# Float32 expert passes on 96 rows, in blocks of 32 and four column groups

**Profile.** The page is one execution under the profiler, slowest core; times in us unless marked ns, Lnnn a source line. Parts: engine busy times, 40 slices in busy tenths (PEclk is TensorE's granted clock), DMA queues, the critical chain, the costliest instruction groups (busy, mean ns, idle before and its releaser), DMA issues.

```text
span 1647.4 us, 19599 instructions
## 1 busy us (share of the span) xinstructions
PE 1590.0 (97%) x7508; PEld 1265.0 (77%) x7508; DVE 1264.1 (77%) x1701; ACT 899.4 (55%) x1033; POOL 31.4 (2%) x45
## 2 busy tenths in 40 slices
PE   5999999989999999998999999999999999999997
PEld 2785657868888788785698888888888888888885
DVE  2945474698787765773768998899888989888897
ACT  3423473322222222345557777777777777777785
POOL 1000000000000000000000000000000000000200
PEclk8999999999999999999999999999999999999999
DMA  9224521363446553232047999999999999999993
GB/s 384 105 77 154 226 103 37 132 238 135 179 153 231 204 199 134 100 126 96 0 165 292 379 368 356 347 393 372 380 357 366 378 362 382 358 379 367 375 419 126
DMA packets 57587, 409.21 MB, mean 248 GB/s; under 512 B 6622, under 2 KB 6654, under 8 KB 10384
## 3 DMA queue, kind: packets, MB, share of 16 engines
q1 hardware_dynamic: 53712, 387.47, 61.6%
q0 software_dynamic: 3776, 20.41, 3.2%
HBM read 403.13 MB, written 4.72 MB: 248 GB/s over the span
## 4 chain that ended last, share of the span: by engine, by line
PE 81%; DVE 11%; ACT 4%; issue 2%; DMA 2%; SPq 0%; DVEq 0%; ACTq 0%
PE PS L465 22%; PE PS L467 22%; PE PS L466 21%; DVE w_lo L1718 2%; DVE w_lo L2395 2%; PE PS L762 2%; PE PS L784 2%; DMA arena<-in_ada 2%; DVE arena L1731 1%; DVE XT L2086 1%; PE PS L1055 1%; PE PS L809 1%; PE PS L475 1%; PE PS L796 1%; DVE arena L1855 1%
## 5 line engine op out<-in xcount | busy, mean ns | idle before, releaser
L2395 DVE TENSOR_TENSOR w_lo<-arena,w_hi 128x2048 fp32r<-128x2048 f32 (+1 forms) x136 | 302.5, 2229 | 38.7 <-ACT w_hi L1582 35.3
L2395 DVE TENSOR_TENSOR w_lo<-raw,w_hi 128x2048 fp32r<-128x2048 f32 (+1 forms) x133 | 295.7, 2227 | 35.1 <-ACT w_hi L1582 32.2
L1582 ACT CAST w_hi<-arena 128x2048 fp32r<-128x2048 f32 x132 | 252.7, 1918 | 39.4 <-PE PS L467 38.9
L1582 ACT CAST w_hi<-raw 128x2048 fp32r<-128x2048 f32 x129 | 247.1, 1918 | 39.4 <-PE PS L467 39.1
L465 PE MATMUL PS<-hT_hi,w_hi 128*128 128x512 f32 (+1 forms) x576 | 215.0, 373 | 5.8 <-DVE arena L2143 3.2
L466 PE MATMUL PS<-hT_lo,w_hi 128*128 128x512 f32 (+1 forms) x576 | 212.9, 370 | 0.0
L467 PE MATMUL PS<-hT_hi,w_lo 128*128 128x512 f32 (+1 forms) x576 | 212.9, 370 | 0.0
L465 PE MATMUL PS<-w_hi,hT_hi 128*128 128x512 f32 (+1 forms) x448 | 178.6, 399 | 1.2 <-DVE w_lo L1718 0.7
L467 PE MATMUL PS<-w_hi,hT_lo 128*128 128x512 f32 (+1 forms) x448 | 174.3, 389 | 0.0
L466 PE MATMUL PS<-w_lo,hT_hi 128*128 128x512 f32 (+1 forms) x448 | 173.6, 387 | 0.0
L1718 DVE TENSOR_TENSOR w_lo<-raw,w_hi 128x2048 fp32r<-128x2048 f32 (+1 forms) x54 | 122.4, 2267 | 24.1 <-ACT w_hi L1181 23.9
(11 more groups left out here) (341 smaller groups left out, 2487.3 us busy)
## 6 DMA issues: line engine op xcount, KB each, us to landing
raw<-in_moe SPq DMA_DIRECT2D x132, 1024.0 KB, 7.5
arena<-in_moe SPq DMA_DIRECT2D x132, 1024.0 KB, 7.3
raw<-in_ffn SPq DMA_DIRECT2D x33, 1024.0 KB, 4.8
raw<-in_dot SPq DMA_DIRECT2D x28, 1024.0 KB, 4.9
raw<-in_ada SPq DMA_DIRECT2D x17, 1024.0 KB, 7.1
raw<-in_out SPq DMA_DIRECT2D x8, 1024.0 KB, 4.8
raw<-in_inb SPq DMA_DIRECT2D x8, 960.0 KB, 4.7
raw<-in_ina SPq DMA_DIRECT2D x5, 1024.0 KB, 5.0
```

Source lines behind the costliest of these rows:

```text
L1582: nc.scalar.copy(w_hi[:, x_slot(j), :], x_raw(n)).then_inc(x_hi, 1)
L2395: last = v.tensor_tensor(w_lo[:, x_slot(j), q], x_raw(NGR * (i % 2) + j)[:, q], w_hi[:, x_slot(j), q].bitcast(F32), ALU.subtract)
```

**Timings so far.**

- median of three runs: 1649.25 us
- the profiled execution, its own time: 1649.25 us
- its span in the profile: 1647.4 us
- TensorE busy: 1590.0 us (97%)
- VectorE busy: 1264.1 us (77%)
- ScalarE busy: 899.4 us (55%)
- chain of waits that ended last, TensorE's share: 81%
- read from memory: 403.13 MB

**Computes.**

```python
def swiglu(h, wg, wu, wd):
    return (jax.nn.silu(h @ wg) * (h @ wu)) @ wd          # wg, wu: 1024 x 2816, wd: 2816 x 1024

def moe_swiglu(h, w_router, wg, wu, wd):
    logits = (h @ w_router).astype(F32)
    top_val, top_idx = lax.top_k(logits, TOP_K)           # TOP_K = 2 of N_EXPERTS = 8
    gates = jax.nn.softmax(top_val, axis=-1)
    comb = jnp.sum(jax.nn.one_hot(top_idx, N_EXPERTS, dtype=F32) * gates[..., None], axis=-2)
    out = jnp.zeros(h.shape, F32)
    for e in range(N_EXPERTS):
        out = out + comb[..., e:e + 1] * swiglu(h, wg[e], wu[e], wd[e]).astype(F32)
    return out.astype(h.dtype)
```

**Change tried.** An expert's block has 96 rows in place of 128, as three blocks of 32. The weights are used as they arrive, in float32, with no high and low parts. The 32 rows of one block are held in one of TensorE's four groups of 32 columns, and the four groups take four different stretches of the weights' columns. Gate and up weights come in three parts of 1024, 1024 and 768 features, with 512 (in the last part 384) moved columns a product; the down products move 256. VectorE turns the middle features in squares of 32. The buffers for incoming tiles grow from six to eleven; the five new ones lie where the halves lay, beside the gathered tokens of every other pair of experts. Up to six further passes, in pairs, take an expert's rows beyond 96 and beyond 192.

```diff
-XRING = 2 * RING
-SLOTS = NE + 4
+CAP = 96
+BLK = CAP // 32
+PARTS = (1024, 1024, 768)
+XRING = 11
+SLOTS = NE + 6
 COLS = SLOTS
...
+        tokens_even = wide[:, 2 * RING - 1, :].rearrange("p (k c) -> p k c", c=256)
+        tokens_odd = XT[:, 0:4, :].rearrange("p a (b c) -> p (a b) c", c=256)
+
+        f_turned = XT[:, 4:8, :].rearrange("p a c -> p (a c)")[:, 0:1536].rearrange("p (n t c) -> p n t c", n=2, c=256)
+
+        def tokens_of(m):
+
+            return tokens_odd if m % 2 else tokens_even
 
...
+        def y_part(t):
+
+            return PS[:, 4 + t // 2, 256 * (t % 2):256 * (t % 2) + 256]
 
...
+        stream = []
+        for first, n in ((0, NE), (NE, 2), (NE + 2, 2), (NE + 4, 2)):
+            steps = [(i, b) for i in range(first, first + n) for b in range(len(PARTS))]
+            for now, last in zip(steps + [None], [None] + steps):
+                if now:
+                    stream += [now + ("gu", k) for k in range(KD)]
+                if last:
+                    stream += [last + ("d", k) for k in range(PARTS[last[1]] // 256)]
+        used_after = {x: n + 1 for n, x in enumerate(stream)}
...
+                        mm(spread_bank(i, tt, n), pickT[0:CAP, of, P * tt:P * tt + P],
+                           gated[0:CAP, 512 * n:512 * n + 512], start=True, stop=True).then_inc(x_z, 1)
+
+            def expert_granule(*x):
+
+                n = used_after[x] - 1
+                eng.wait_ge(x_full[n % XRING], 16 * (n // XRING + 1))
+                return x_raw(n)
+
+            def gate_up(i, b):
+
+                x = tokens_of(i // 2)
+                n = PARTS[b] // 2
+                if b == 0 and i in LAST:
+                    eng.wait_ge(x_late, 4 * (i - NE) + 4)
+                    eng.wait_ge(x_sq, 2 * (i - NE) + 4)
+                if b == 0:
+                    eng.wait_ge(x_tokens, 4 * (i // 2) + 4)
+                for k in range(KD):
+                    w = expert_granule(i, b, "gu", k)
+                    for t in range(BLK):
+                        part = BLK * (len(PARTS) * i + b) + t
+                        if k == 0 and part >= BLK:
+                            eng.wait_ge(x_h, part - BLK + 1)
+                        own = slice(P * (i % 2) + 32 * t, P * (i % 2) + 32 * t + 32)
+                        for c in range(4):
+                            last = mm(PS[32 * c:32 * c + 32, t, 0:n], x[:, k, own], w[:, n * c:n * c + n], start=k == 0,
+                                      stop=k == KD - 1)
+                        if k == KD - 1 and t < BLK - 1:
+                            last.then_inc(x_bank, 1)
                     last.then_inc(x_used, 1)
...
-                def down(s, fs=(0, 1)):
-                    j = fpos[("d", s, 0)]
-                    hi, lo = granule_of(j)
-                    eng.wait_ge(x_tlo, FC * i + s + 1)
-                    if s == 0 and 0 < i < NE:
-                        eng.wait_ge(x_kept, 2 * i)
-                    elif s == 0 and i:
-                        eng.wait_ge(x_yg, 2 * (i - NE) + 2)
-                    for f in fs:
-                        a = slice(P * f, P * f + P)
-                        for n in range(2):
-                            cs = slice(1024 * f + 512 * n, 1024 * f + 512 * n + 512)
-                            last = split3(PS[:, 4 + n, :], f_hi[:, s % 2, a], f_lo[:, s % 2, a], hi[:, cs], lo[:, cs],
-                                          s == 0 and f == 0, s == FC - 1 and f == 1)
-                    if fs[-1]:
-                        last.then_inc(x_used, 1)
...
+            def down(i, b):
+
+                part = len(PARTS) * i + b
+                f = f_turned[:, part % 2, :, :]
+                for t in range(BLK):
+                    eng.wait_ge(x_turned, BLK * part + t + 1)
+                if b == 0 and 0 < i < NE:
+                    eng.wait_ge(x_kept, 2 * i)
+                elif b == 0 and i:
+                    eng.wait_ge(x_yg, 2 * (i - NE) + 2)
+                for k in range(PARTS[b] // 256):
+                    w = expert_granule(i, b, "d", k)
+                    for kk in range(2):
+                        first = b == 0 and k == 0 and kk == 0
+                        for t in range(BLK):
+                            for q in range(4):
+                                at = 1024 * kk + 256 * q
+                                last = mm(y_part(t)[32 * q:32 * q + 32, :], f[:, t, 64 * k + 32 * kk:64 * k + 32 * kk + 32],
+                                          w[:, at:at + 256], start=first and t % 2 == 0,
+                                          stop=b == len(PARTS) - 1 and k == PARTS[b] // 256 - 1 and kk == 1,
+                                          skip_group_check=True)
+                    last.then_inc(x_used, 1)
...
+                for i in range(first, first + n):
+                    for b in range(len(PARTS)):
+                        gate_up(i, b)
+                        beside(i, 2 * b)
+                        if b:
+                            down(i, b - 1)
+                        elif i > first:
+                            down(i - 1, len(PARTS) - 1)
+                        beside(i, 2 * b + 1)
+                down(first + n - 1, len(PARTS) - 1)
...
-            def high(i, j):
-
-                eng.wait_ge(x_used, NGR * i + j + 1 - RING)
-                n = NGR * (i % 2) + j
-                eng.wait_ge(x_full[n % XRING], 16 * (FC * (i // 2) + n // XRING + 1))
-                nc.scalar.copy(w_hi[:, x_slot(j), :], x_raw(n)).then_inc(x_hi, 1)
-
...
+            def expert_passes(first, n):
+
+                for i in range(first, first + n):
+                    for b in range(len(PARTS)):
+                        w = PARTS[b] // 4
+                        for t in range(BLK):
+                            part = BLK * (len(PARTS) * i + b) + t
+                            if t < BLK - 1:
+                                eng.wait_ge(x_bank, (BLK - 1) * (len(PARTS) * i + b) + t + 1)
+                            else:
+                                eng.wait_ge(x_used, used_after[i, b, "gu", KD - 1])
+                            if part > 1:
+                                eng.wait_ge(x_h, part - 1)
+                            act(sg[:, part % 2, 0:w], PS[:, t, w:2 * w], ACT.Silu).then_inc(x_silu, 1)
...
+            def gate_y(i):
+
+                eng.wait_ge(x_used, used_after[i - 1, 2, "d", 2])
                 if i > NE:
                     eng.wait_ge(x_z, 4 * (i - NE))
                     eng.wait_ge(x_out, (i - NE) // 2 * 2 + 2 if i % 2 else i - NE)
                 else:
                     eng.wait_ge(x_base, 6)
+                for n in range(2):
+                    for q in (2 * n, 2 * n + 1):
+                        a, c = slice(32 * q, 32 * q + 32), slice(256 * q, 256 * q + 256)
+                        for t in range(BLK):
+                            last = v.tensor_tensor(gated[32 * t:32 * t + 32, c], y_part(t)[a, :], gbf[a, c], ALU.mult)
+                    last.then_inc(x_yg, 1)
...
-            def low(i, j, halves=(0, 1)):
-                eng.wait_ge(x_hi, NGR * i + j + 1)
-                q = slice(1024 * halves[0], 1024 * halves[-1] + 1024)
-                last = v.tensor_tensor(w_lo[:, x_slot(j), q], x_raw(NGR * (i % 2) + j)[:, q],
-                                       w_hi[:, x_slot(j), q].bitcast(F32), ALU.subtract)
-                if halves[-1]:
-                    last.then_inc(x_lo, 1)
...
+            def expert_passes(first, n):
+
+                for i in range(first, first + n):
+                    for b in range(len(PARTS)):
+                        w = PARTS[b] // 4
+                        for t in range(BLK):
+                            part = BLK * (len(PARTS) * i + b) + t
+                            eng.wait_ge(x_silu, part + 1)
+                            if part > 1:
+                                eng.wait_ge(x_turned, part - 1)
+                            v.tensor_tensor(hh[:, part % 2, 0:w], PS[:, t, 0:w], sg[:, part % 2, 0:w], ALU.mult).then_inc(x_h, 1)
+                            eng.wait_ge(x_h, part + 1)
+                            v.transpose(f_turned[:, part // BLK % 2, t, 0:w], hh[:, part % 2, 0:w]).then_inc(x_turned, 1)
...
+            def expert_stream(first, n, experts):
+
+                for at, (i, b, kind, k) in enumerate(stream):
+                    if not first <= i < first + n:
+                        continue
+                    if at >= XRING:
+                        eng.wait_ge(x_used, at - XRING + 1)
+                    elif at < RING:
+                        eng.wait_ge(dve_done, after(f"lo {users[at][-1]}"))
+                    elif at < 2 * RING:
+                        eng.wait_ge(dve_done, after("projected 1"))
                     else:
+                        eng.wait_ge(pe_done, after(f"used {in_slot[(at - 2 * RING) % RING]}"))
+                    name, j = ("moe_d", 4 * b + k) if kind == "d" else ("moe_gu", KD * b + k) if b < 2 else ("moe_last", k)
```

(180 more changed lines are left out.)

264 lines of the change are left out of this document (30 added, 234 removed).

**Effect.** New time over old: 0.9654, so faster.

The changed kernel takes 1591.95 us (median of four runs, 1591.73 to 1593.23) against 1649.32 us: 0.9654 of the time before, with a 95% interval of 0.9638 to 0.9671.

A forecast was written before the change was run, and what follows sets the result against it. The prediction took TensorE as the limit before and transfers after, at 88.5 us a pass. Eight passes save 8 x 7.5 = 60 us, the end adds about 2 us: 1,591 us, range 1,566 to 1,640.

The forecast's parts named there:

- float32 sets stream without a visible fill: Expert products on TensorE: 0.87 us a set is pure streaming, the other 0.2 us a fill that hides in long runs.
- the strongest fear: Expert products, above all down: fill not hidden, 1.07 us a set, 106 us a pass, about 1,730 us; slower in all 0.15.
- transfers as the new limit: Expert stage loads: 34.6 MB in 86 us needs 401 GB/s, above the 391 seen, so a pass takes 88.5 us.
- The 86 us a pass: Expert stage on TensorE: 27 full tiles at 2.6 us and 8 narrow ones at 1.96 us make about 86 us.
- a measured pass of about 96 us: Expert stage before the change: one pass follows another after about 96 us, the base for saving 7.5 us a pass.
- the end: After the last expert products: grows by about 2 us, from twelve small VectorE gating operations and spreading by float32 products.
- further passes: Expert stage: an expert with over 96 rows adds two passes, ending near 1,730 us; slower in all 0.15.

**Why the prediction was near, and which steps of it failed.**

**The main cause: a pass costs TensorE less time.** Passes without gathers went from 93.0 or 93.4 us to 85.2 us, and TensorE set the pace before and after. Before, a tile was 12 split products at 0.227 us, 2.72 us, and 33 tiles made 89.8 us; after, it is three sets of four float32 products that run at once, 2.57 us, or 1.93 us for the narrow tiles, and a pass is 85.2 us of products and nothing else. So the products give 4.6 us a pass. Most of the rest is the turning of the middle features, which left TensorE for VectorE. Its eleven turns took 2.5 us a pass in the trace before. With the turns left out of the kernel before, an undisturbed pass fell from 93.0 to 89.9 us, its products alone, so turns and the short gaps beside them are worth 3.1 us. Eight passes give about 37 us by the products and 25 by the turns; gathers and the end, by an estimate from the same traces, give back some 7. These 55 us are 2 short of the 57 that the change saved. Measured over the whole kernel, leaving out the turns gave 19 us, as TensorE then waited 5.9 us for low parts.

**Right: float32 sets stream without a visible fill.** The prediction priced a full tile at 2.6 us, from a burst of 1.07 us at granted clock 1.00 and one of 1.94 us at 0.50. The tiles measured 2.57 us, the narrow ones 1.93 (1.96 forecast), and the down tiles 2.60. A set took 0.86 us for 512 columns, 0.64 for 384 and 0.43 for 256, in proportion to the columns. So the strongest fear, that products with only 256 moved columns each pay a fill, did not come true. The granted clock was 1.00, the 2.4 GHz level, in the stretches of the expert stage.

**Wrong: transfers as the new limit.** The prediction raised the pass from 86 to 88.5 us because 391 GB/s was the fastest transfer in its rows. With half of every tile's bytes left out, the changed kernel took 1592.75 us, the same as with all of them. With most of the third block's products left out instead, it took 1552.94 us, the transfers ran at 419 to 420 GB/s, and only then did TensorE wait for tiles. The 391 GB/s was the pace at which the old kernel freed buffers: its queue of loads stood 636.5 us waiting for VectorE to be done with one. The Trainium skill's page "HBM Reference", section "Specifications (TRN2)", puts a core streaming alone at about 425 GB/s; the 419 to 420 GB/s of that run agree within 2%.

**Wrong: the sum left out the gathers.** The 86 us a pass held the expert products alone. Every second pass also gathers the tokens of the next pair, and takes 90.3 us in place of 85.2; that is 2.6 us a pass on average. The step that was too high (2.5 us for transfers) and the one that was left out nearly cancelled: the prediction had 88.5 us, and the six passes between the first copies of finished rows, at 980.5 us, and the last, at 1508.1 us, average 87.9. The total of 1,591 us against 1591.95 owes its closeness to that, which is luck.

**Missing: what the turns were worth.** The prediction subtracted from a measured pass of about 96 us, so their time was in its sum, but it named only the products as what counts. They were 3.1 of the 7.9 us by which an undisturbed pass shrank (93.0 to 85.2).

**Nearly right: the end.** About 2 us more was forecast. From the end of the last expert product to the end of the span it went from 14.5 us (1632.94 to 1647.4) to 16.8 us (1572.14 to 1588.9): twelve gating operations on 32 rows take 5.20 us.

**Did not happen: further passes.** Both kernels read 403.13 MB, so no expert had over 96 rows on these inputs. Without the cut in rows the change would have lost: with one block's products made twice, as many as 128 rows need, the kernel took 1819.98 us.

**What to carry to other kernels.**

Full-width float32 need not lose to a three-way split: when the rows come in blocks of 32 and four column groups run at once, a set of four products costs time in proportion to the columns it moves (0.86 us for 512, 0.43 for 256), and every block of 32 rows that is not needed is time saved (28.4 us a pass here). A transfer rate seen while something else sets the pace is no ceiling; halve the bytes, or cut the products, to learn which of the two waits. After such a change count everything that stays on the limiting engine: gathers, turns and copies weigh more once the main products shrink.

**What the runs showed that was not expected.**

- Products in different column groups can start out of program order. With gate and up products issued group by group, a later product started at 1202.55 us, before records of earlier ones at 1202.74 and 1203.17, and a pass without gathers took 109.1 us, not the 179 us (estimate) that waiting in order would give. The Trainium skill's page "TensorE: Matmul & The Clock Gate", section "Part 3: Packing small matmuls — row/col tiling", has products start and end strictly in program order; the starts in this trace differ, and the measurement decides.
- A gather between sets costs more than its products. Before, the eight products of a gather took 0.95 us, 0.12 us apart; after, a pass with four gathers takes 90.32 us and one without 85.17, so 1.29 us for the same products. The Trainium skill's page "TensorEngine Tiling (Array Packing)", section "Key Properties", says that a change of tiling mode drains the engine, and the trace is in line with that: about 0.35 us more for the way there and back. No run separates the drain from other costs at the change.
- The share of time in which the DMA engines are occupied says little about a limit. Before, it was 0.95 at 365 GB/s while no engine's waits in the expert stage named a weight tile's transfer; with half of the bytes it was still 0.64 at 204 GB/s.
